# mLSTM products within a chunk and for the state in three rounded passes, heads 0 to 6, with single head buffers

## The chip, the cores and the metric

The kernel runs on one core of a Trainium2 chip. The metric is the device time of one execution in microseconds. A core has five engines that work side by side and meet through semaphores: TensorE (PE, with its weight loads PEld), VectorE (DVE), ScalarE (ACT), GpSimd (POOL) and SyncE (SP), which here only issues transfers.

## The reference, cut to what matters

One inference step of a backbone of two layers: layer 0 has an RG-LRU and a Fourier mixer, layer 1 a chunkwise bidirectional mLSTM with 8 heads, over 128 context and 1024 latent tokens. The change lies in the mLSTM; per head and direction, over chunks of 128 tokens:

```python
def step(carry, xs):
    C, n, m = carry
    ...
    s = jnp.einsum('bhtd,bhsd->bhts', qc, kc) * jnp.exp(dmat - m_row[..., None])
    num = (jnp.einsum('bhts,bhsv->bhtv', s, vc)
           + w_inter[..., None] * jnp.einsum('bhtd,bhdv->bhtv', qc, C))
    den = jnp.sum(s, axis=-1) + w_inter * jnp.einsum('bhtd,bhd->bht', qc, n)
    hc = num / jnp.maximum(jnp.abs(den), jnp.exp(-m_row))[..., None]
    ...
    C_new = decay[..., None, None] * C + jnp.einsum('bhs,bhsd,bhsv->bhdv', wk, kc, vc)
    n_new = decay[..., None] * n + jnp.einsum('bhs,bhsd->bhd', wk, kc)
    return (C_new, n_new, m_new), hc
```

After it y = sigmoid(o) * h * silu(z), the output projection, and the residual. All is float32.

## The kernel before

Every large product of the kernel is made of three TensorE passes of float32 operands rounded to a shorter form (fp32r): a high part (the value rounded, written by ScalarE) and a low part (the value less its high part, written by VectorE) of each side, and high times high, high times low, low times high are summed in PSUM. `project` (line 120) does so for a tile of 128 output columns and all 1152 tokens, in 8 channel blocks k of nine matmuls of 384 columns. In the mLSTM only the projections are rounded; the small products of a head are float32 matmuls, each of which stands in the trace as two records.

The mLSTM (line 2507) is a loop over j = 0 to 8. Turn j projects q (job 0) and k (job 1) of head j and, woven into these two jobs, does head h = j - 1; turn 8 projects the output gates of head 7 and the first output products instead. Queues run in the order in which they are written. On TensorE a turn from j = 2 on is (line 2803): job 0 with the transposes of k (`turn_k`, line 2730) before block 0, the scores (line 2732) before block 2, the transposes of the finished rows of head h - 1 (`turn_h`, line 2744) before block 5; then step 0; then job 1 with steps 1 to 7, one before each block from 1 on; then step 8. In turn 1 the transposes stand before block 1, the scores before block 3, and no rows are turned. Step s (line 2748) makes for both directions the state product of a chunk (line 2765, `KW` times `V`, not in step 8), the numerators within the chunk (line 2772, `DM` times `V`) and from step 1 on the carried part (line 2774, `QW` times the state `C`). `V` has a column of ones, so a product has 257 columns.

Step 0 waits for `p_ready` (scores weighed), the weighed k rows, V and, from head 1 on, `post_out`: all five parts of `finish_y` of head h - 1, as steps and turned rows share PSUM banks.

ScalarE in a turn (line 2844): high part of the weights of job 1 (line 2847), 18 weighings of k rows into `KW` (line 2841), evacuation of q_t after job 0 (line 2856), the next weights, the exponential of the next head's `DM` (line 2831), evacuation of k_t after job 1 (line 2858), with which the turn ends.

VectorE (line 2977): low part of the weights of job 1 (line 115), head scalars, `weigh_scores` (six instructions of line 2916, then the carry product `QW` times q, line 2921, then `p_ready`), `finish_y` of head h - 1 (line 2932, five parts), step 0, the low part of the next weights, and steps 1 to 8 with one of four exponent passes for the next head (line 2897) behind each of steps 1 to 4. A step is two state updates (line 2949), three tiny instructions for the denominator (lines 2955 to 2957) and two scalings of rows (lines 2960, 2963).

SP (line 2650) issues for a turn, after step 8 of the head before: the carry rows `QW`, the state, the gate of head h, the next `DM` and V, the weights, and, among the weights, the store of y and of the context state. q_t, k_t, V and the gate have two buffers each, one a parity of heads. GpSimd has nothing to do in the mLSTM. Its finish_y in the RG-LRU phase (lines 684 and 689) has four instructions a channel block, in pairs of 128 and 1024 columns; line 326 is the low part of an output weight, done by VectorE or GpSimd.

## Time and profile before

| | |
|---|---|
| time, median of 3 runs | 1972.46 us (1972.31 to 1972.96) |
| time of the profiled execution | 1972.35 us |
| its span, first to last instruction | 1970.8 us |
| TensorE busy | 1940.2 us, 98% |
| VectorE busy | 1189.1 us, 60% |
| ScalarE busy | 736.2 us, 37% |
| GpSimd busy | 112.1 us, 6% |
| the mLSTM's heads, from head 0's first transpose to the last steps | about 1325 to 1770 us of the span |

A row of the order of time merges like instructions that follow each other: "x4" is four records, the first number is the start of the first, the second the time to the end of the last. A TensorE record contains a fixed latency that overlaps the next one, so the price of a pass is read from start to start and not from its length. Consecutive ScalarE or VectorE records overlap by some 0.1 us in the same way. What stands in brackets at a row's end is the engine's idle time ahead of it and what ended that.

### The profile page before, as it was taken

Reading aid. Unit: us, or ns where it says so; the run is one execution under the profiler, and the core shown is the slowest. Engines: PE = TensorE matmul, PEld = TensorE weight load, DVE = VectorE, ACT = ScalarE, POOL = GpSimd, SP = SyncE. Lnnn points to the kernel's source line nnn. Section 1 sums busy time; section 2 is a strip of 40 time slices with the busy share of each in tenths; the row PEclk is TensorE's granted clock in tenths of the full one; section 3 lists DMA queues with packets and bytes.
Section 4 is the critical chain, followed back from the end, with each engine's and each line's share of the span. In section 5 each row is a group of like instructions: output and inputs, shape, how many; then the busy total and the mean of one; then the engine's idle time right before and its main releaser. Section 6 shows DMA issues by size and latency. Waiting matters only on the chain.

```text
span 1970.8 us, 28968 instructions
## 1 busy us (share of the span) xinstructions
PE 1940.2 (98%) x11964; PEld 1817.0 (92%) x11964; DVE 1189.1 (60%) x1855; ACT 736.2 (37%) x1084; POOL 112.1 (6%) x121
## 2 busy tenths in 40 slices
PE   6999999999999999999999999999999999999998
PEld 4999999999998888899999999999999999998887
DVE  5688888544654376777666544426767666454344
ACT  6677775222234355343333322322111222324322
POOL 0032312000020000010010000000000000000000
PEclk9999999999999999999999999999999999999999
DMA  8212211633235554132222233271444444525554
GB/s 313 70 50 67 64 52 49 240 132 121 90 99 173 178 166 150 58 103 68 68 79 76 68 113 96 77 232 56 140 143 153 153 153 153 113 82 185 179 171 144
DMA packets 247014, 240.01 MB, mean 122 GB/s; under 512 B 16296, under 2 KB 211936, under 8 KB 246768
## 3 DMA queue, kind: packets, MB, share of 16 engines
q1 hardware_dynamic: 242000, 225.63, 36.6%
q0 software_dynamic: 4736, 12.65, 1.8%
q8 instruction: 87, 1.43, 0.3%
q14 instruction: 31, 0.25, 0.1%
q10 hardware_dynamic: 160, 0.05, 0.0%
HBM read 189.63 MB, written 48.66 MB: 121 GB/s over the span
## 4 chain that ended last, share of the span: by engine, by line
PE 93%; ACT 2%; DVE 2%; DMA 1%; issue 1%; SPq 1%; DVEq 0%; ACTq 0%
PE psum_groups L132 33%; PE psum_groups L1288 20%; PE psum_groups L1968 8%; PE psum_extra L1968 6%; PE psum_groups L1978 5%; PE psum_extra L1978 3%; PE psum_groups L2772 3%; PE psum_extra L2765 3%; PE psum_groups L2774 3%; PE psum_groups L746 1%; PE psum_groups L1066 1%; PE psum_groups L1989 1%; PE psum_groups L150 1%; PE psum_groups L2732 1%; PE psum_groups L1055 1%; PE psum_extra L1080 1%
## 5 line engine op out<-in xcount | busy, mean ns | idle before, releaser
L1288 PE MATMUL psum_groups<-w_out,y_tile_hi 128*128 128x512 f32 x1008 | 317.5, 394 | 0.0
L132 PE MATMUL psum_groups<-h_hi,w_hi 128*128 128x384 f32 x1296 | 312.1, 348 | 1.0 <-ACT v_rest L2199 0.7
L132 PE MATMUL psum_groups<-h_lo,w_hi 128*128 128x384 f32 x1296 | 296.4, 336 | 0.0
L132 PE MATMUL psum_groups<-h_hi,w_lo 128*128 128x384 f32 x1296 | 296.3, 336 | 0.0
L132 PEld LDWEIGHTS psum_groups<-h_hi,w_hi 128*128 128x128 f32 x1296 | 230.6, 189 | 7.6 <-issue 3.3
L132 PEld LDWEIGHTS psum_groups<-h_lo,w_hi 128*128 128x128 f32 x1296 | 232.7, 188 | 0.0
L132 PEld LDWEIGHTS psum_groups<-h_hi,w_lo 128*128 128x128 f32 x1296 | 232.2, 188 | 0.0
L1288 PEld LDWEIGHTS psum_groups<-w_out,y_tile_hi 128*128 128x128 f32 x1008 | 189.6, 188 | 42.4
L1288 PE MATMUL psum_groups<-w_out,y_tile_lo 128*128 128x512 f32 x504 | 198.1, 393 | 0.0
L1288 PEld LDWEIGHTS psum_groups<-w_out,y_tile_lo 128*128 128x128 f32 x504 | 94.8, 188 | 20.9
L309 DVE TENSOR_TENSOR y_tile_lo<-y_tile_raw,y_tile_hi 128x512 fp32r<-128x512 f32 x126 | 80.0, 685 | 33.9 <-ACT y_tile_hi L305 33.5
L115 DVE TENSOR_TENSOR w_lo<-w_raw,w_hi 128x1024 fp32r<-128x1024 f32 x56 | 83.9, 1498 | 27.3 <-ACT w_hi L111 25.1
L326 DVE TENSOR_TENSOR w_out<-w_out_raw,w_out 128x1024 fp32r<-128x1024 f32 x28 | 34.2, 1223 | 88.6 <-ACT w_out L321 88.6
L2772 PE MATMUL psum_groups<-v_rows,decay_matrix 128*128 128x257 f32 x288 | 84.7, 380 | 0.0
L305 ACT ACTIVATE y_tile_hi<-y_tile_raw 128x512 fp32r<-128x512 f32 x126 | 72.5, 623 | 21.9 <-DMA y_tile_raw<-y_scratch 21.0
L2774 PE MATMUL psum_groups<-state,q_carry 128*128 128x257 f32 x256 | 76.3, 379 | 0.0
L111 ACT ACTIVATE w_hi<-w_raw 128x1024 fp32r<-128x1024 f32 x56 | 59.1, 1058 | 29.9 <-DMA w_raw<-in_w_in_o 17.5
L2949 DVE SCALAR_TENSOR_TENSOR state<-state,head_decay,psum_extra 128x257 f32<-128x257 f32 x112 | 49.0, 479 | 29.3 <-PE psum_extra L2765 27.0
L2765 PE MATMUL psum_extra<-v_rows,k_rows 128*128 128x257 f32 x256 | 65.9, 380 | 0.0
L2831 ACT ACTIVATE decay_matrix<-decay_matrix 128x2304 f32<-128x2304 f32 x8 | 17.0, 2127 | 121.1 <-DVEq L2899 121.1
L2772 PEld LDWEIGHTS psum_groups<-v_rows,decay_matrix 128*128 128x128 f32 x288 | 54.5, 190 | 7.7 <-DVE h_rows L2963 0.3
L2774 PEld LDWEIGHTS psum_groups<-state,q_carry 128*128 128x128 f32 x256 | 48.4, 189 | 7.1
(496 smaller groups left out, 3909.3 us busy)
## 6 DMA issues: line engine op xcount, KB each, us to landing
y_tile_raw<-y_scratch SPq DMA_DIRECT2D x126, 256.0 KB, 2.9
w_raw<-in_w_in_o SPq DMA_DIRECT2D x44, 512.0 KB, 10.1
w_raw<-in_w_in_e SPq DMA_DIRECT2D x32, 512.0 KB, 4.0
w_mod_rest<-in_w_mod SPq DMA_DIRECT2D x4, 4096.0 KB, 15.6
y_scratch<-mixed_y POOLq DMA_DIRECT2D x16, 576.0 KB, 3.2
v_rows<-value_scratch SPq DMA_DIRECT2D x8, 1152.0 KB, 13.4
y_scratch<-out_gate SPq DMA_DIRECT2D x8, 1152.0 KB, 14.3
w_out_raw<-in_w_out_e SPq DMA_DIRECT2D x16, 512.0 KB, 5.2
```

The lines of the kernel that those rows point to most:

```text
L111: act.activation(WHI[:, slot, :], WRAW[:, slot, :], ACT.Copy).then_inc(w_hi, 1)
L115: dve.tensor_tensor(WLO[:, slot, :], WRAW[:, slot, :], WHI[:, slot, :].bitcast(F32), ALU.subtract).then_inc(w_lo, 1)
L132: ins = pe.matmul(PS[:, group, j, 0:JW], w[:, slot, k * P:(k + 1) * P], h(k0 + k)[:, j * JW:(j + 1) * JW], start=start and k == 0 and m == ...
L305: act.activation(y_hi_at(l, n, c), y_raw_at(l, n, c), ACT.Copy).then_inc(yo_hi, 1)
L309: eng.tensor_tensor(y_lo_at(l, n, c), y_raw_at(l, n, c), y_hi_at(l, n, c).bitcast(F32), ALU.subtract).then_inc(yo_lo, 1)
L1288: ins = pe.matmul(bank(n), y, w[part], start=k == 0 and m == 0, stop=k == 2 * KC - 1 and m == 2)
L1968: ins = pe.matmul(BANKS[p][:, j, :], w[wn][:, k * P:(k + 1) * P], h[hn][:, k, j * JQ:(j + 1) * JQ], start=OPENS[p] and k == 0 and m == 0, ...
L1978: ins = pe.matmul(bank[:, i // 2, i % 2 * DV:(i % 2 + 1) * DV], h[hn][:, k, i * P:(i + 1) * P], w[wn][:, k * DV:(k + 1) * DV], start=opens ...
L2765: pe.matmul(KV[d][:, 0:DV1], KW[:, d, t * P:(t + 1) * P], V[q][:, t, :], start=True, stop=True).then_inc(kv_done, 1)
L2772: ins = pe.matmul(NUM[d][:, 0:DV1], DM[q][:, d, cols], V[q][:, t, :], start=True, stop=s == 0)
L2774: ins = pe.matmul(NUM[d][:, 0:DV1], QW[:, d, cols], C[(s - 1) % 2][:, d, :], start=False, stop=True)
L2949: dve.scalar_tensor_tensor(C[s % 2][:, d, :], C[(s - 1) % 2][:, d, :], DC[:, d, tiles[d]:tiles[d] + 1], KV[d][:, 0:DV1], ALU.mult, ALU.add ...
```

## The change

In heads 0 to 6 (`rounded(h)`) the state products and the numerators within a chunk become three passes of rounded parts; the carried part and head 7 stay float32. V gets one more column, of zeros (258). High parts lie in new buffers `VHI`, `KWHI`, `DMHI`; low parts are written over the values themselves (`VLO` on `V`, `KWLO` on `KW`, `DMLO` on `DM`). ScalarE makes all high parts: the first part of V at the turn's start, ahead of the weights, then, behind the weighing of k, k in two halves, the scores in three, and the second part of V. GpSimd makes the low parts of k, VectorE those of V and of the scores; the latter stand between the carry product and `p_ready`, and with that ahead of `finish_y`.

To make room, q_t, k_t, V and the gate have one buffer each. So the evacuation of q_t waits for `p_ready`, that of k_t for the scores; the gate of a head is loaded when the y before it is stored; and V of the next head is loaded in two parts, tiles 0 and 3 to 6 after step 6, tiles 1, 2, 7 and 8 after step 8. The first part is what step 0 and steps 3 to 6 use. On SP these loads stand at the end of a turn, ahead of the next turn's carry rows. The exponent passes on VectorE stand behind steps 1, 2, 4 and 5. The diff, cut to its core (the rest renames buffers, drops parities and makes the ones):

```diff
+        V_PARTS = (((0, 1), (3, 7)), ((1, 3), (7, 9)))
+        def rounded(h):
+            return h < H - 1
...
+            def load_values(j, part):
+                for t0, t1 in V_PARTS[part]:
+                    sp.dma_start(V[:, t0:t1, 0:DV], v_dram[j, t0 * P:t1 * P].rearrange("(t p) c -> p t c", p=P)
+                                 ).then_inc(v_in[part][0], 16)
...
                 if qkv and ml:
-                    sp.wait_ge(*((y_out, h * 16 - 16) if post else (d_args, 1)))
-                    load_gate(h, 1 - p)
+                    if not post:
+                        sp.wait_ge(d_args, 1)
                     load_weights_of(j, p)
...
-                if qkv:
-                    sp.dma_start(V[p][:, :, 0:DV], v_dram[j].rearrange("(t p) c -> p t c", p=P)).then_inc(v_in[0], 16)
+                    for part in range(2):
+                        load_values(0, part)
...
+                if qkv and ml:
+                    if post:
+                        sp.wait_ge(y_out, h * 16)
+                    load_gate(h)
+                    for part, s in enumerate((6, 8)):
+                        multiplied(sp, h, s)
+                        load_values(j, part)
...
             pool.wait_ge(new_m_out, 32)
+            for h in range(H - 1):
+                for d in range(2):
+                    pool.wait_ge(kw_hi, 2 * h + d + 1)
+                    pool.tensor_tensor(KWLO[:, d, :], KW[:, d, :], KWHI[:, d, :].bitcast(F32), ALU.subtract).then_inc(kw_lo, 1)
...
                     pe.wait_ge(p_ready, h + 1)
-                    k_rows_out(pe, h)
-                    pe.wait_ge(*since(v_in, 16 * (h + 1)))
+                    if rounded(h):
+                        pe.wait_ge(kw_lo, 2 * h + 2)
+                    else:
+                        k_rows_out(pe, h)
                     if post:
                         pe.wait_ge(post_out, h * 5)
+                if s < 2:
+                    if rounded(h):
+                        pe.wait_ge(v_lo, 4 * h + 2 * s + 2)
+                    else:
+                        pe.wait_ge(*since(v_in[s], 32 * (h + 1)))
...
+                def products(bank, left, left_hi, left_lo, t, stop):
+                    if not rounded(h):
+                        return pe.matmul(bank[:, 0:DV1], left, V[:, t, 0:DV1], start=True, stop=stop)
+                    for m, (x, v) in enumerate(((left_hi, VHI), (left_hi, VLO), (left_lo, VHI))):
+                        ins = pe.matmul(bank[:, 0:DVP], x, v[:, t, :], start=m == 0, stop=stop and m == 2)
+                    return ins
...
-                        pe.matmul(KV[d][:, 0:DV1], KW[:, d, t * P:(t + 1) * P], V[q][:, t, :], start=True, stop=True
-                                  ).then_inc(kv_done, 1)
+                        products(KV[d], KW[:, d, cols], KWHI[:, d, cols], KWLO[:, d, cols], t, True).then_inc(kv_done, 1)
...
-                    ins = pe.matmul(NUM[d][:, 0:DV1], DM[q][:, d, cols], V[q][:, t, :], start=True, stop=s == 0)
+                    ins = products(NUM[d], DM[q][:, d, cols], DMHI[:, d, cols], DMLO[q][:, d, cols], t, s == 0)
...
+            def values_hi(h, part):
+                act.wait_ge(*since(v_in[part], 32 * (h + 1)))
+                for t0, t1 in V_PARTS[part]:
+                    act.activation(VHI[:, t0:t1, 0:DV], V[:, t0:t1, 0:DV], ACT.Copy).then_inc(v_hi, 1)
+
+            def k_rows_hi(h):
+                k_rows_out(act, h)
+                for d in range(2):
+                    act.activation(KWHI[:, d, :], KW[:, d, :], ACT.Copy).then_inc(kw_hi, 1)
+
+            def scores_hi(h, q):
+                if h:
+                    multiplied(act, h - 1, 8)
+                for r, (t0, t1) in enumerate(ROUNDS):
+                    act.wait_ge(ks_out, h * 3 + r + 1)
+                    w = slice(t0 * P, t1 * P)
+                    act.activation(DMHI[:, :, w], DM[q][:, :, w], ACT.Copy).then_inc(p_hi, 1)
...
                 if ml:
+                    if rounded(h):
+                        values_hi(h, 0)
                     w_split_hi(act, *pair(j, jobs(j)[0] + 1))
...
                     weigh_k(h)
+                    if rounded(h):
+                        k_rows_hi(h)
+                        scores_hi(h, 1 - p)
+                        values_hi(h, 1)
...
                     if n == 0:
-                        ins = act.activation(by_bank(QT[p][:]), group, ACT.Copy, scale=float(DK) ** -0.5)
+                        if ml:
+                            act.wait_ge(p_ready, h + 1)
+                        ins = act.activation(by_bank(QT[:]), group, ACT.Copy, scale=float(DK) ** -0.5)
                     elif n == 1:
-                        ins = act.activation(by_bank(KT[p][:]), group, ACT.Copy)
+                        if ml:
+                            act.wait_ge(ks_done, h * 6 + 6)
+                        ins = act.activation(by_bank(KT[:]), group, ACT.Copy)
...
                 dve.wait_ge(carry_in, h * 32 + 32)
-                ch.link(dve.tensor_tensor(QW[:], QW[:], QT[q][:].unsqueeze(1).to_broadcast([P, 2, T]), ALU.mult))
+                ch.link(dve.tensor_tensor(QW[:], QW[:], QT[:].unsqueeze(1).to_broadcast([P, 2, T]), ALU.mult))
                 dve.wait_ge(ks_out, h * 3 + 3)
+                if rounded(h):
+                    for r, (t0, t1) in enumerate(ROUNDS):
+                        dve.wait_ge(p_hi, h * 3 + r + 1)
+                        w = slice(t0 * P, t1 * P)
+                        ins = dve.tensor_tensor(DMLO[q][:, :, w], DM[q][:, :, w], DMHI[:, :, w].bitcast(F32), ALU.subtract)
+                    ch.link(ins)
                 dve.sem_inc(p_ready, 1)
...
+            def values_lo(h, part):
+                for n, (t0, t1) in enumerate(V_PARTS[part]):
+                    dve.wait_ge(v_hi, 4 * h + 2 * part + n + 1)
+                    dve.tensor_tensor(VLO[:, t0:t1, 0:DV], V[:, t0:t1, 0:DV], VHI[:, t0:t1, 0:DV].bitcast(F32), ALU.subtract
+                                      ).then_inc(v_lo, 1)
...
                 elif qkv:
+                    values_lo(h, 0)
                     split(1)
                     head_scalars(h)
                     weigh_scores(h, q)
                     if post:
-                        finish_y(h - 1, p)
+                        finish_y(h - 1)
+                    values_lo(h, 1)
                     steps(0)
                     split(2)
-                    for s in range(1, 8):
-                        steps(s)
-                        if s < 5:
-                            exponents(j, p, (s - 1,))
-                    steps(8)
+                    steps(1)
+                    exponents(j, p, (0,))
+                    steps(2)
+                    exponents(j, p, (1,))
+                    steps(3, 4)
+                    exponents(j, p, (2,))
+                    steps(5)
+                    exponents(j, p, (3,))
+                    steps(6, 7, 8)
```

## Rows read from the trace of the kernel before

**Rows 1.** Busy us by stretch, one head: five engines; granted clock, DMA share.

```profile
1425.31:1477.28 51.97, 51.97 (x290) 49.15 (x289) 35.47 (x82) 11.14 (x24) 0.00 (x0) 1.00 0.47 145
```

**Rows 2.** TensorE in order of time, in a step: start us, us, line, operation.

```profile
1398.51 1.03 PE L2765 MATMUL psum_extra<-v_rows,k_rows 128*128 128x257 f32 x4
...
1401.64 0.69 PE L132 MATMUL psum_groups<-h_lo,w_hi 128*128 128x384 f32 x3
...
1402.69 1.03 PE L2765 MATMUL psum_extra<-v_rows,k_rows 128*128 128x257 f32 x4
```

**Rows 3.** TensorE in order of time, V projection: ends of 54 intervals.

```profile
1196.02 0.28 PE L1978 MATMUL psum_groups<-w_hi,h_lo 128*128 128x256 f32 x1
...
1202.47 0.28 PE L1978 MATMUL psum_extra<-w_hi,token_sum_lo 128*128 128x256 f32 x1
```

**Rows 4.** TensorE, ScalarE, VectorE in order of time, at one head; [idle before].

```profile
1425.31 0.60 PE L2730 MATMUL psum_groups<-ident,k_t 128*128 128x128 f32 x4
...
1442.95 1.03 PE L2765 MATMUL psum_extra<-v_rows,k_rows 128*128 128x257 f32 x4
...
1423.77 1.13 ACT L2858 ACTIVATE k_t<-psum_groups 128x1152 f32<-128x1152 f32 x1 [9.15 <-PE psum_groups L132]
1424.80 1.05 ACT L111 ACTIVATE w_hi<-w_raw 128x1024 fp32r<-128x1024 f32 x1
1425.94 2.17 ACT L2841 ACTIVATE k_rows<-psum_groups,token_scalars 128x128 f32<-128x128 f32 x8
1427.95 2.74 ACT L2841 ACTIVATE k_rows<-psum_extra,token_scalars 128x128 f32<-128x128 f32 x10
...
1430.65 3.25 DVE L2916 TENSOR_TENSOR decay_matrix<-decay_matrix,psum_groups 128x512 f32<-128x512 f32 x6 [2.16 <-PE psum_groups L2732]
1433.82 2.55 DVE L2921 TENSOR_TENSOR q_carry<-q_carry,q_t 128x2304 f32<-128x2304 f32 x1
1436.94 1.88 DVE L2932 SCALAR_TENSOR_TENSOR out_gate<-out_gate,psum_groups 128x512 f32<-128x512 f32 x3 [0.57 <-PE psum_groups L2744]
1438.74 1.01 DVE L2932 SCALAR_TENSOR_TENSOR out_gate<-out_gate,psum_extra 128x512 f32<-128x512 f32 x2
```

**Rows 5.** Groups by line and shape, ScalarE: xcount; busy us, mean ns.

```profile
L305 ACT ACTIVATE y_tile_hi<-y_tile_raw 128x512 fp32r<-128x512 f32 x126 | 72.5, 623 | 21.9 <-DMA y_tile_raw<-y_scratch 21.0
```

**Rows 6.** One line: xcount, ns min/median/max, first and last start us.

```profile
L115 DVE TENSOR_TENSOR w_lo<-w_raw,w_hi x56: 1212/1225/3430, 31.8 to 1725.1; 128x1024 fp32r<-128x1024 f32 x56
...
L326 POOL TENSOR_TENSOR w_out<-w_out_raw,w_out x4: 2371/2393/2940, 543.5 to 551.1; 128x1024 fp32r<-128x1024 f32 x4
```

**Rows 7.** VectorE, then GpSimd, in order of time, in the RG-LRU.

```profile
105.56 0.68 DVE L892 TENSOR_TENSOR gate_weights_lo<-gate_weights,gate_weights_hi 128x512 fp32r<-128x512 f32 x1
106.16 1.62 DVE L894 TENSOR_TENSOR xa_convolved_lo<-xa_convolved,xa_convolved_hi 128x1155 fp32r<-128x1155 f32 x1
107.70 3.42 DVE L115 TENSOR_TENSOR w_lo<-w_raw,w_hi 128x1024 fp32r<-128x1024 f32 x1
...
105.73 4.31 POOL L684 TENSOR_TENSOR tanh_then_state<-tanh_then_state 128x128 f32<-128x128 f32 x2 [31.24 <-DVE lru_final L928]
110.11 3.29 POOL L689 TENSOR_TENSOR mixed_y<-tanh_then_state,z_silu 128x128 f32<-128x128 f32 x2
```

**Rows 8.** Head 0: first transpose; line 2765, whose first start is step 0.

```profile
1324.97 0.60 PE L2730 MATMUL psum_groups<-ident,k_t 128*128 128x128 f32 x4
...
L2765 PE MATMUL psum_extra<-v_rows,k_rows x256: 377/380/383, 1339.0 to 1762.6; 128*128 128x257 f32 x128
```

**Rows 9.** DMA issues: names, queue, count, KB each, median us to landing.

```profile
q_carry<-gate_rows_latent SPq DMA_DIRECT2D x8, 1024.0 KB, 7.2
```

**Rows 10.** Busy us by stretch, near the start and at the end.

```profile
36.20:40.20 4.00, 3.97 (x12) 4.00 (x13) 3.44 (x4) 3.88 (x4) 0.00 (x0) 0.50 1.11 364
1965.40:1968.90 3.50, 0.00 (x0) 0.00 (x0) 2.18 (x4) 0.91 (x3) 0.00 (x0) 0.99 0.10 39
1968.90:1970.80 1.90, 0.00 (x0) 0.00 (x0) 0.00 (x0) 0.00 (x0) 0.00 (x0) 0.50 0.53 205
```

More of the change, by code:

```diff
@@ L2508, in mlstm @@
         z = [h_at]
-        by_parity = [(sb(f"q_t_{p}", [P, T], at=z), sb(f"k_t_{p}", [P, T], at=z)) for p in range(1)]
-        V0 = sb("v_rows_0", [P, NT, DV1], at=z)
-        DM0 = sb("decay_matrix_0", [P, 2, T], at=z)
+        VHI = sb("v_rows_hi", [P, NT, DVP], F32R, at=z)
+        KWHI = sb("k_rows_hi", [P, 2, T], F32R, at=z)
+        DMHI = sb("decay_matrix_hi", [P, 2, T], F32R, at=z)
+        assert z[0] >= h_at + EARLY * 8 * D + 4 * 2 * 2 * 4 * P
+        QT, KT = sb("q_t", [P, T], at=z), sb("k_t", [P, T], at=z)
+        VLO = sb("v_rows_lo", [P, NT, DVP], F32R, at=list(z))
+        V = sb("v_rows", [P, NT, DVP], at=z)
         last_at = list(z)
@@ L2514, in mlstm @@
         TZ = sb("z_tanh", [P, T], at=last_at)
-        G = [sb(f"out_gate_{p}", [P, 2 * T], at=z) for p in range(2)]
-        V1 = sb("v_rows_1", [P, NT, DV1], at=z)
-        by_parity.append((sb("q_t_1", [P, T], at=z), sb("k_t_1", [P, T], at=z)))
+        DMLO = [sb("decay_matrix_lo_0", [P, 2, T], F32R, at=list(z))]
+        DM0 = sb("decay_matrix_0", [P, 2, T], at=z)
+        G = sb("out_gate", [P, 2 * T], at=z)
         TOK = sb("token_scalars", [P, 3, 2, H, NT], at=z)
@@ L2729, in k_and_scores @@
                         if r < 3:
-                            ins = pe.transpose(dst, KT[q][:, cols], IDENT[:])
+                            ins = pe.transpose(dst, KT[:, cols], IDENT[:])
                         else:
-                            ins = pe.matmul(dst, KT[q][:, cols], QT[q][:, cols], start=True, stop=True,
+                            ins = pe.matmul(dst, KT[:, cols], QT[:, cols], start=True, stop=True,
                                             skip_group_check=True)
@@ L3005, in body @@
                     split(5)
+                    ch.link(dve.memset(V[:, :, DV:DV1], 1.0))
                     weigh_scores(h, q)
-                    finish_y(h - 1, p)
+                    finish_y(h - 1)
                     steps(0)
@@ L3033, in on_vector @@
             values_over(dve)
-            for p in range(2):
-                dve.memset(V[p][:, :, DV:DV1].rearrange("p t o -> p (t o)"), 1.0).then_inc(ones_ready, 1)
+            dve.memset(V[:, :, DV:DV1], 1.0)
+            ch.link(dve.memset(V[:, :, DV1:DVP], 0.0))
+            ch.link(dve.tensor_copy(VHI[:, :, DV:DVP], V[:, :, DV:DVP]))
+            dve.tensor_tensor(VLO[:, :, DV:DVP], V[:, :, DV:DVP], VHI[:, :, DV:DVP].bitcast(F32), ALU.subtract
+                              ).then_inc(ones_ready, 1)
             values_stored(dve)
@@ L3040, in on_vector @@
             dve.wait_ge(g_ready, 2)
-            finish_y(H - 1, 1, False)
+            finish_y(H - 1, False)
             wo_split_lo(dve, 1, 0, 5)
```

42 lines of the change are left out of this document (25 added, 17 removed).

## The prediction

> **What bounds the kernel now.** I read the busy time by stretch first. From one head's start to the next TensorE is busy 51.97 of 51.97 us at a granted clock of 1.00 (2.4 GHz), VectorE 35.47, ScalarE 11.14, GpSimd not at all [rows 1]. So in the eight heads of the mLSTM a nanosecond off TensorE's stream is a nanosecond off the end, as long as nobody makes TensorE wait; VectorE is the next engine. Then I read TensorE's order of time for the price of a product, then the places where GpSimd and VectorE subtract at the same moment, then the start of a head on three engines. Times written S + x count from a head's first transpose, S.
>
> **The products: what TensorE is spared.** An f32 product of 257 columns is two records. One step in the middle of a head lasts 1402.69 - 1398.51 = 4.18 us [rows 2] and holds nine rounded passes of 384 columns and six f32 products. Six rounded passes take 1402.69 - 1401.64 = 1.05 us, 0.175 each, so a product is (4.18 - 9 x 0.1755) / 6 = 0.433 us. What replaces it is three rounded passes of 258 columns, each with weights of its own. The nearest row is the V projection, with just that pattern at 256 columns: 54 passes from 1196.02 to 1202.47, 0.1194 each [rows 3]; two more columns at the slope to 384 ((0.1755 - 0.1194)/128) give 0.1203, three passes 0.361. Saved: 0.0725 a product. A rounded head has 16 state products and 18 within a chunk, 34; seven heads have 238: 238 x 0.0725 = **17.3 us**. Bounds: 0.068 (0.122 a pass) to 0.075, 16.2 to 17.9.
>
> The Trainium skill has another price: in "TensorE: Matmul & The Clock Gate", section "Back-to-back issue gap", N/2.4 + 2.5 ns, here 110 ns a pass. The row shows 119.4 at fewer columns; by the page 24.7 us would be saved, by the row 17.3, and the row decides.
>
> **What the parts cost the other engines.** Per rounded head: ScalarE rounds 2304 elements of each partition three times (V, k, scores); VectorE subtracts V in four and the scores in three instructions; GpSimd subtracts k in two of 1152. Sizes: ScalarE 0.62 us for 512 and 1.06 for 1024 [rows 4, 5], VectorE 1.22 for 1024 and GpSimd 2.39 for 1024 [rows 6], so 2.67 estimated for 1152. By the sums there is room: VectorE's 35.5 grow to about 41, ScalarE's 11 to about 17. What counts is the stretch from S to step 0, because step 0 now waits for all of it; in the head shown S is 1425.31 and step 0 comes at 1442.95, S + 17.64 [rows 4].
>
> **ScalarE to the first k half.** Before, k_t's evacuation starts 1.54 before S; step 8 loses two products' savings, 0.15, so it ends at S - 0.26. Behind it the first part of V is now rounded (256 and 1024 elements, 1.27 with the usual overlap of 0.1), then w_hi from S + 0.9 to 1.95, then the 18 weighings of k, 4.75 as now [rows 4], to S + 6.8. The first half of KWHI ends at S + 7.95 (1.13 for 1152 columns, as k_t's), and GpSimd starts at **S + 8.0**.
>
> **The collision.** GpSimd and VectorE have never both run here in the mLSTM. Where they do, in the RG-LRU, rows show the price [rows 7]. VectorE's w_lo, 1.22 alone, takes 3.42: it begins at 107.70 and ends at 111.12, 1.08 after GpSimd's first pair ends at 110.04. GpSimd's pair (128 then 1024 columns) takes 4.31, as its second waited for VectorE's 1155-column subtraction, which itself needed 1.62 (1.22 x 1155/1024 would be 1.38), since GpSimd's first had come in between two VectorE instructions that stood back to back. So two instructions with both inputs in SBUF do not overlap, each waits for the other's end, and they alternate. This is the first of seven such places, one a channel block, and the longest w_lo of the kernel is 3.43 [rows 6].
>
> In the new head everything after S + 8.0 has both inputs in SBUF. VectorE reaches the carry product (L2921) at S + 8.51 [rows 4]. Then: GpSimd's first half to 10.67; the carry product, 2.55 less the 0.14 that w_lo too saved by having been queued, to 13.1; GpSimd's second half, 2.6, to 15.7; the three low score parts, 1.08 + 1.14 + 0.33, to 18.25. Scores ready at S + 18.35. The order hardly matters: whoever goes first, the sum is the same while both queues are full, and the rounded scores are there by S + 11.5. finish_y stands behind it on VectorE, 1.88 + 1.01 less overlap = 2.81 [rows 4], and step 0 waits for its last part, as its banks hold the turned rows: S + 21.15, TensorE goes on at S + 21.25, a **wait of 3.6 us**. Heads 1 to 6 have it: 21.6. Head 0 has no finish_y, but also no turn ahead of step 0, which comes at 1339.0 - 1324.97 = S + 14.0 [rows 8]: 18.45 - 14.0 = 4.4. Sum **26.0 us**.
>
> **Late next, and covered parts.** After the wait step 0's VectorE work comes behind the second V part (1.37), to about S + 25; step 1's numerators come at about the same time, and moving the exponent passes to steps 1, 2, 4 and 5 leaves one step without any in the middle. I cost this at nothing; bounds 0 to 0.3 a head. The first V subtraction, 1.6, lies in the 2.16 that VectorE sits idle before the scores [rows 4]. q_t's single buffer: its evacuation waits for the scores too, done by S + 19.5, before job 1 at S + 22.7. On SP's queue two loads of V now stand ahead of the carry rows, which land 7.2 after issue [rows 9]; with 0.5 MB ahead about S + 10, just under the collision. The first V load is issued after step 6, 7 us ahead of S; 640 KB must land in 6.5, and 1024 KB of carry rows take 7.2. Nothing, with a bound of 1 us a head. The gate's load now waits for the store of y; both are done long before finish_y wants them. Head 7 and the output are unchanged but for a small memset.
>
> **Sum.** The profiled execution: span 1970.8, time 1972.35, 0.1 under the median 1972.46. 1972.35 - 17.3 + 26.0 = **1981.0 us**. The wait per head that would eat the saving is 17.3 / 7 = 2.5. With the wait 3.1 to 4.5 a head and the other bounds: 1976.5 to 1988.
>
> **Rivals.**
> The collision stays off the path (say GpSimd does not hold up these VectorE forms). Then the scores are ready by S + 13.8, finish_y ends at S + 16.6, under 17.64; the whole 17.3 remain: 1955. For it: no trace of the kernel shows L2921's form beside GpSimd. Against: w_lo is the same operation on the same places, and was held seven times. 12 in 100.
> VectorE runs its three low parts in one go, ahead of GpSimd's second half: finish_y beside that half, TensorE at S + 18.6, a wait of 1.0 in six heads and 4.4 in head 0: -17.3 + 10.4, 1965.5. Against: GpSimd came in between back-to-back instructions. 12 in 100.
> The clock falls in the waits. After the last matmul (1965.3) the granted clock is 0.99 for 3.5 us, then 0.50, which is 1.2 GHz; and from 36.2 to 40.2, after sparse work, 12 passes take the 4 us of 23 [rows 10], 1.8 lost. If every wait did that: 7 x 1.8 = 12.6, 1994. My waits are 3.6 to 4.4, at the edge. 10 in 100. The Trainium skill says in "TensorE: Matmul & The Clock Gate", section "HAM oscillation — how this bites in real kernels", that a gap in each turn of a loop is paid with a cold clock each time; the end of the trace agrees for one gap of over 3.5 us, and no loop here shows it.
> V lands late, and ScalarE's whole chain with it: 1 us a head, 1988. 6 in 100.
> The passes cost the page's 110 ns: 1973.6. The 54 passes speak against it; 2 in 100.
>
> **How the numbers follow.** The forecast has 58 in 100, of which 50 above 1976.4 and 8 under it. 0.2% (3.9 us) is about what a measurement of this kernel can tell from no change. Slower: 50 + 10 + 6 = 66. Same: 8 + 2 = 10. Faster: 24. The range leaves out the 1955 and half of the clock's case (every wait or nearly so), 17 in 100: 1963 to 1990; the forecast's own is 1976.5 to 1988.
>
> **What the trace after would show.** Right: rounded passes of 258 columns every 0.12 us; TensorE idle about 3.6 us before step 0 in heads 1 to 6, ended by VectorE's finish_y, and about 4.4 in head 0, ended by the low scores; GpSimd's two subtractions at some 2.7 and 5 us; the carry product at 4.6 instead of 2.55; no waits in steps 1 to 8. Wrong: a carry product of 2.55 beside a running GpSimd, TensorE without idle time there, a granted clock under 1.00 after a wait, or ScalarE waiting for V at the head's start.

## The result and the profile after

The changed kernel takes 1994.40 us (median of 4 runs, 1991.73 to 1994.86) beside 1972.71 us for the kernel before (1972.31 to 1975.13): a ratio of 1.0104 [1.0088, 1.0120], 21.7 us slower. The direction of the forecast is right, its 1981.0 and the end of its range, 1990, are not. The profiled execution lasted 1994.03 us.

From the page of the changed kernel, its span and the busy time of each engine:

```profile
span 1992.5 us, 29624 instructions
PE 1934.1 (97%) x12202; PEld 1822.4 (91%) x12202; DVE 1247.3 (63%) x1907; ACT 781.5 (39%) x1147; POOL 160.9 (8%) x135
```

TensorE is busy 6 us less than before in a span 21.7 us longer, so some 28 us of idle time are new. Its waits say where most of it lies (engine, line waited at, releaser: us in total, times, longest):

```profile
PE psum_extra L2798 <- DVE out_gate L3018: 21.9, 6, 3.8
...
PE psum_extra L2798 <- DVEq L3003: 4.0, 1, 4.0
```

L2798 is the three passes of a product, and the instruction that waits is the first of step 0: seven waits, one in each rounded head, 25.9 us. Six are ended by the last part of `finish_y` (L3018), the one of head 0 by the release behind the low score parts (L3003). The forecast was 26.0, but reckoned from start to start: without a wait step 0 would begin at S + 17.64, in head 0 at S + 14.0. Counted like that the seven waits are 27.1 us, since a wait in the profile begins only at the end of the last record.

Busy us by stretch, head 0, head 1 and head 2, from a head's first transpose to the next one's; the last three columns are granted clock, DMA share and GB/s:

```profile
1324.67:1377.59 52.92, 48.91 (x298) 47.69 (x296) 41.21 (x79) 17.65 (x34) 7.60 (x2) 0.94 0.32 56
1377.59:1432.39 54.80, 51.23 (x324) 49.98 (x323) 43.29 (x89) 17.63 (x34) 7.66 (x2) 0.97 0.55 138
1432.39:1487.21 54.82, 51.24 (x325) 49.98 (x323) 43.27 (x89) 17.65 (x34) 7.67 (x2) 0.97 0.57 137
```

Where [rows 1] had 51.97 us, all busy, at a clock of 1.00, a head now has 54.8. TensorE waits 3.58 of them in head 2, which leaves 51.24 busy; the forecast was 51.97 less 2.47, 49.5. And the clock is 0.97, in head 0 0.94. So most of the products' saving is not to be seen in the busy time: a second loss stands beside the wait.

One head in order of time, ScalarE, GpSimd, VectorE, TensorE; S is 1432.39:

```profile
1431.00 1.13 ACT L2927 ACTIVATE k_t<-psum_groups 128x1152 f32<-128x1152 f32 x1 [4.40 <-PE psum_groups L132]
...
1439.00 2.22 ACT L2893 ACTIVATE k_rows_hi<-k_rows 128x1152 fp32r<-128x1152 f32 x2
...
1440.25 7.67 POOL L2736 TENSOR_TENSOR k_rows_lo<-k_rows,k_rows_hi 128x1152 fp32r<-128x1152 f32 x2 [47.15 <-ACT k_rows_hi L2893]
...
1442.75 2.63 DVE L2995 TENSOR_TENSOR q_carry<-q_carry,q_t 128x2304 f32<-128x2304 f32 x1 [1.76 <-DMA q_carry<-gate_rows_latent]
1445.41 5.07 DVE L3001 TENSOR_TENSOR decay_matrix_lo<-decay_matrix,decay_matrix_hi 128x1024 fp32r<-128x1024 f32 x3
1450.69 1.88 DVE L3018 SCALAR_TENSOR_TENSOR out_gate<-out_gate,psum_groups 128x512 f32<-128x512 f32 x3 [0.22 <-DVE decay_matrix_lo L3001]
1452.49 1.01 DVE L3018 SCALAR_TENSOR_TENSOR out_gate<-out_gate,psum_extra 128x512 f32<-128x512 f32 x2
...
1449.50 0.69 PE L132 MATMUL psum_groups<-h_hi,w_lo 128*128 128x384 f32 x3
1453.77 0.35 PE L2798 MATMUL psum_extra<-v_rows_hi,k_rows_hi 128*128 128x258 f32 x1 [3.58 <-DVE out_gate L3018]
```

This is the forecast's chain: GpSimd starts at S + 7.86 (8.0), the low score parts end at S + 18.1 (18.25), `finish_y` at S + 21.1 (21.15), TensorE goes on at S + 21.38 (21.25). GpSimd's pair takes 7.67 where two alone take 2 x 2.65, and the low score parts take 5.07 where they take 2.70 alone.

Then TensorE after that wait, in order of time, and the same stretch with the granted clock of each us:

```profile
1454.67 0.28 PE L2798 MATMUL psum_groups<-v_rows_lo,decay_matrix_hi 128*128 128x258 f32 x1
...
1455.13 0.42 PE L2798 MATMUL psum_groups<-v_rows_lo,decay_matrix_hi 128*128 128x258 f32 x1
1455.35 0.42 PE L2798 MATMUL psum_groups<-v_rows_hi,decay_matrix_lo 128*128 128x258 f32 x1
1455.57 1.16 PE L132 MATMUL psum_groups<-h_hi,w_hi 128*128 128x384 f32 x3
1456.53 1.16 PE L132 MATMUL psum_groups<-h_lo,w_hi 128*128 128x384 f32 x3
...
1458.38 0.28 PE L2798 MATMUL psum_extra<-v_rows_hi,k_rows_hi 128*128 128x258 f32 x1
1458.50 0.28 PE L2798 MATMUL psum_extra<-v_rows_lo,k_rows_hi 128*128 128x258 f32 x1
```

```profile
1453.77:1454.77 1.00, 1.00 (x8) 1.00 (x9) 1.00 (x3) 0.00 (x0) 0.00 (x0) 1.00 0.36 147
1454.77:1455.77 1.00, 1.00 (x7) 1.00 (x6) 0.61 (x2) 0.00 (x0) 0.00 (x0) 0.56 1.00 415
1455.77:1456.77 1.00, 1.00 (x4) 1.00 (x4) 0.86 (x4) 0.00 (x0) 0.00 (x0) 0.50 1.00 392
...
1457.77:1458.77 1.00, 1.00 (x7) 1.00 (x7) 0.76 (x1) 0.00 (x0) 0.00 (x0) 0.74 0.53 134
```

In this head TensorE comes back at 2.4 GHz, does nine passes 0.12 us apart, and then, with work in hand and busy the whole time, falls to 1.2 GHz: the passes stand 0.21 to 0.22 apart, and three projection passes take 0.96 instead of 0.53. At 1458.4 it is back at 2.4 GHz. Work thus takes 1.8 times as long for some 3.4 us, which costs about 1.5.

The other six waits have such a stretch too, but the fall does not come at the same place. Read in quarters of a us, it comes 1.3 us after step 0's start in head 1, 1.1 in head 2, then 0.7, 0.5 and 0.3, and 0.2 us ahead of it in head 6, whose first pass already runs at 1.2 GHz:

```profile
1672.50:1673.50 1.00, 0.00 (x1) 0.03 (x1) 1.00 (x3) 0.00 (x0) 0.00 (x0) 0.92 0.00 0
1673.50:1674.50 1.00, 1.00 (x5) 1.00 (x6) 0.94 (x2) 0.00 (x0) 0.00 (x0) 0.50 0.35 143
```

In head 0 it comes 0.7 us ahead of step 0 and the low clock lasts 6.8 us, at a price of about 2.7. The Trainium skill has this in "TensorE: Matmul & The Clock Gate", section "HAM oscillation — how this bites in real kernels": a gap in each turn of a loop is paid with a slow clock each time. The trace agrees for these waits, 7 of 7; shorter waits further down are not all paid like that.

So the account from the trace is -17.3 for the products, +27.1 of waits, and 6 x 1.5 + 2.7 = 11.7 for the clock: +21.5, where the spans differ by 21.7.

### The profile page after: what moved, and what is told of

Same layout as the page of the kernel before. It is cut to its first block, busy times and chain, and to the rows that moved or that the text cites. A ratio compares the mean times of both kernels' runs of the same rounds, so it can differ in the third digit from the quotient of the medians.

```text
span 1992.5 us, 29624 instructions
## 1 busy us (share of the span) xinstructions
PE 1934.1 (97%) x12202; PEld 1822.4 (91%) x12202; DVE 1247.3 (63%) x1907; ACT 781.5 (39%) x1147; POOL 160.9 (8%) x135
## 4 chain that ended last, share of the span: by engine, by line
PE 87%; DVE 6%; DMA 3%; ACT 2%; issue 1%; SPq 1%; ACTq 0%; DVEq 0%
PE psum_groups L132 29%; PE psum_groups L1288 19%; PE psum_groups L1968 8%; PE psum_extra L1968 6%; PE psum_groups L1978 5%; PE psum_extra L1978 3%; PE psum_groups L2815 3%; DMA q_carry<-gate_rows_latent 3%; PE psum_groups L2798 2%; PE psum_extra L2798 2%; DVE decay_matrix_lo L3001 2%; PE psum_groups L746 1%; PE psum_groups L1066 1%; DVE q_carry L2995 1%; PE psum_groups L1989 1%; PE psum_groups L150 1%
## 5 line engine op out<-in xcount | busy, mean ns | idle before, releaser
L2736 POOL TENSOR_TENSOR k_rows_lo<-k_rows,k_rows_hi 128x1152 fp32r<-128x1152 f32 x14 | 48.9, 3513 | 552.9 <-ACT k_rows_hi L2893 552.9
L3035 DVE SCALAR_TENSOR_TENSOR state<-state,head_decay,psum_extra 128x257 f32<-128x257 f32 x112 | 49.0, 480 | 30.3 <-PE psum_extra L2796 18.4
L2798 PE MATMUL psum_extra<-v_rows_hi,k_rows_hi 128*128 128x258 f32 x112 | 33.3, 297 | 25.9 <-DVE out_gate L3018 21.9
L1968 PE MATMUL psum_groups<-h_hi,w_lo 128*128 128x288 f32 x240 | 51.4, 295 | 0.0
L1968 PE MATMUL psum_groups<-h_hi,w_hi 128*128 128x288 f32 x240 | 51.4, 295 | 0.0
```

What stands on the lines that cost most here:

```text
L1968: ins = pe.matmul(BANKS[p][:, j, :], w[wn][:, k * P:(k + 1) * P], h[hn][:, k, j * JQ:(j + 1) * JQ], start=OPENS[p] and k == 0 and m == 0, ...
L2736: pool.tensor_tensor(KWLO[:, d, :], KW[:, d, :], KWHI[:, d, :].bitcast(F32), ALU.subtract).then_inc(kw_lo, 1)
L2798: ins = pe.matmul(bank[:, 0:DVP], x, v[:, t, :], start=m == 0, stop=stop and m == 2)
L3035: dve.scalar_tensor_tensor(C[s % 2][:, d, :], C[(s - 1) % 2][:, d, :], DC[:, d, tiles[d]:tiles[d] + 1], KV[d][:, 0:DV1], ALU.mult, ALU.add ...
```

## The experiments

All edits are to the changed kernel; each time has the kernel before, on the same chip, beside it. My theory: the collision makes the wait, as forecast, and the falls of the clock make the 13 us that the forecast lacks. The rivals: the passes save less than the rows said, or the work behind step 0 became late.

### e1_warm: TensorE kept busy in the wait

```diff
                     job(0, {0: turn_k, 2: scores, 5: turn_before} if post else {1: turn_k, 3: scores})
+                    if rounded(h):
...
+                        for _ in range(22 if post else 30):
+                            ins = pe.matmul(PX[:, 1, 256:512], H2HI[:, 0, 0:P], H2HI[:, 0, 0:256], start=True, stop=True,
+                                            skip_group_check=True)
...
                     do_step(0)()
```

> TensorE does rounded passes of 256 columns into an unused half bank while it would wait for step 0 (30 in head 0, 22 in heads 1 to 6, some 2.6 to 3.6 us); their results are not used. Nothing that step 0 waits for changes, so it should start where it does now, S + 21.2. Theory (the sum of collision waits, 26.0, less the saving, 17.3, plus half clock after each wait, 13.0): the granted clock stays at 1.00 after step 0's start and the 13 us go: 1981.4, between 1979 and 1984. Rival (the clock reading is a by-product; the steps are slower for another reason, the passes' weight loads or step 0's VectorE work): 1994 as before, whatever the clock reads.

Measured: 1982.42 us (1982.09 to 1983.14) beside 1972.88, ratio 1.0048 [1.0031, 1.0065]. TensorE in order of time at head 2, a head as one stretch, and its waits at step 0:

```profile
1445.96 2.79 PE L2849 MATMUL psum_extra<-h_hi 128*128 128x256 f32 x22
1449.70 0.36 PE L2798 MATMUL psum_extra<-v_rows_hi,k_rows_hi 128*128 128x258 f32 x1 [0.95 <-DVE out_gate L3028]
```

```profile
1449.70:1503.24 53.54, 52.36 (x345) 51.22 (x346) 42.78 (x90) 17.64 (x32) 5.31 (x2) 1.00 0.57 140
```

```profile
PE psum_extra L2798 <- DVE out_gate L3028: 6.4, 6, 1.2
```

Step 0 starts at S + 21.37 (S is 1428.33 here), 3.74 us after the first of the new passes, which follows the projection at once (1445.96 to 1449.70), so the wait is as long as ever; only what TensorE does in it is different. The edit also makes the last part of `finish_y` wait for these passes (lines left out above), but that part has no idle time ahead of it. About 1 us of idleness stays, the clock is 1.00, and no fall follows any of the seven waits. The transfers are not the cause of the fall either: one us after step 0's start they run at full share in both kernels, 1.00 in the changed one as its clock falls, and here, at full clock,

```profile
1450.70:1451.70 1.00, 1.00 (x9) 1.00 (x8) 0.86 (x4) 0.00 (x0) 0.00 (x0) 1.00 1.01 419
```

From head 0's first transpose to head 7's this kernel takes 370.66 us and the changed one 382.21: the seven falls cost 11.6. The medians agree: the passes give back 12 us, and the kernel is 9.5 us slower than before instead of 21.7. The sum of the forecast, -17.3 + 26.0 = +8.7, is what a kernel whose clock holds shows, to within 0.9. The theory stands; a loss in the passes or behind step 0 has at most that 0.9 to itself.

### e4_no_low: the products without the collision and without the wait

```diff
-            for h in range(H - 1):
-                for d in range(2):
-                    pool.wait_ge(kw_hi, 2 * h + d + 1)
-                    pool.tensor_tensor(KWLO[:, d, :], KW[:, d, :], KWHI[:, d, :].bitcast(F32), ALU.subtract).then_inc(kw_lo, 1)
...
-                    for m, (x, v) in enumerate(((left_hi, VHI), (left_hi, VLO), (left_lo, VHI))):
+                    for m, (x, v) in enumerate(((left_hi, VHI), (left_hi, VLO), (left_hi, VHI))):
...
-                        ins = dve.tensor_tensor(DMLO[q][:, :, w], DM[q][:, :, w], DMHI[:, :, w].bitcast(F32), ALU.subtract)
```

> Left out: the low parts of k and of the scores; the third pass takes the high parts again, so TensorE's passes stay three of 258 columns. This measures the saving alone. Theory: finish_y ends by S + 16, nothing waits, 1972.5 - 17.3 = 1955.2, between 1954 and 1957, and TensorE has no idle time in heads 0 to 6. Rival (the carry rows, which land at S + 10.4 behind the loads of V, hold step 0 by themselves): each us past S + 17.6 adds 6 to 7, with 2 us a head 1969.

Measured: 1954.49 us (1953.85 to 1955.63) beside 1972.88, ratio 0.9908 [0.9891, 0.9924], 18.4 us faster. A head as one stretch:

```profile
1382.72:1432.19 49.47, 49.47 (x326) 48.50 (x325) 38.32 (x87) 17.64 (x32) 0.00 (x0) 1.00 0.62 157
```

No wait and no fall: 51.97 - 49.47 = 2.50 us a head is the price of the passes, where the forecast had 34 x 0.0725 = 2.47. The term was right, and everything that the changed kernel loses comes from what these two low parts cause. Of the 18.4, seven heads by 2.50 make 17.5. The other 0.9 lies ahead of the change in the profiled executions: head 0's first transpose comes at 1324.03, in the kernel before at 1324.97.

### e2_finish_first: `finish_y` ahead of the low score parts

```diff
                 ch.link(dve.tensor_tensor(QW[:], QW[:], QT[:].unsqueeze(1).to_broadcast([P, 2, T]), ALU.mult))
+
+            def scores_lo(h, q):
                 dve.wait_ge(ks_out, h * 3 + 3)
...
                     if post:
                         finish_y(h - 1)
+                    scores_lo(h, q)
                     values_lo(h, 1)
```

> finish_y stands ahead of the three low score parts on VectorE, so that it runs beside GpSimd's second half (one SBUF input) and not after the collisions. Theory: lock-step ends at S + 18.4 as before, finish_y is inside it, step 0 at S + 18.6, a wait of 1.0 in heads 1 to 6, no half clock there; head 0 as now (4.0 and about 3 of clock): 1972.5 - 17.3 + 6 + 7 = 1968, between 1965 and 1972. Rival (VectorE's work between S and step 0 is simply too long, in whatever order): wait 3.6 and 1994.

Measured: 1973.45 us in the median of ten runs, but from 1965.75 to 1978.63, beside 1972.88; ratio 1.0005 [0.9992, 1.0019]. The execution that was profiled is the shortest, 1965.75. Its GpSimd and VectorE in order of time at head 2, and TensorE's waits at step 0:

```profile
1433.90 7.67 POOL L2736 TENSOR_TENSOR k_rows_lo<-k_rows,k_rows_hi 128x1152 fp32r<-128x1152 f32 x2 [42.83 <-ACT k_rows_hi L2893]
...
1436.42 2.59 DVE L2995 TENSOR_TENSOR q_carry<-q_carry,q_t 128x2304 f32<-128x2304 f32 x1 [1.80 <-DMA q_carry<-gate_rows_latent]
1439.05 1.88 DVE L3020 SCALAR_TENSOR_TENSOR out_gate<-out_gate,psum_groups 128x512 f32<-128x512 f32 x3
...
1441.78 2.69 DVE L3003 TENSOR_TENSOR decay_matrix_lo<-decay_matrix,decay_matrix_hi 128x1024 fp32r<-128x1024 f32 x3
```

```profile
PE psum_extra L2798 <- DVEq L3005: 8.6, 7, 4.0
```

`finish_y`, which reads PSUM, now runs beside GpSimd's second half, at its usual 1.88 and 1.01, and the low score parts find GpSimd done and take 2.69. The wait is 0.75 to 0.79 in heads 1 to 6, and after none of these does the clock fall; only head 0, which has no `finish_y` to put there, keeps 4.0 and its fall. So the collision's place in the queue, not its size, makes most of the wait. The spread I had not expected. The rows show a place for it: the carry product is released by its transfer at 1436.42, at about the moment at which GpSimd's first half ends (1433.90 + 2.6). If the rows land a little later, GpSimd is already in its second half, the carry product takes twice as long, and `finish_y` stands behind it. The four longest runs, 1977.81 us and more, have a mean granted clock of 0.994 to 0.996 on record, the shortest 0.999, which fits more falls of the clock in them. That the order makes the spread was a guess here; the next two runs tested it.

### e5_carry_first and e7_finish_and_carry_first: the carry rows issued earlier

```diff
                 if ml:
-                    spread(QW, 1, h, carry_in)
+                    if not post:
+                        spread(QW, 1, h, carry_in)
...
                     for part, s in enumerate((6, 8)):
                         multiplied(sp, h, s)
+                        if part:
+                            spread(QW, 1, j, carry_in)
                         load_values(j, part)
```

e5 has this edit alone, e7 has it together with that of e2.

> SP issues the next head's carry rows ahead of the second load of V, alone; nothing else differs from the changed kernel. They land some 2 us sooner than S + 10.4. Theory (step 0 waits for the sum of what the two engines do one after the other from S + 8.0, whatever the order, so a carry row that comes sooner only swaps the order): wait 3.6 and half clock as now, 1994, between 1991 and 1996. Rival (the late carry rows are a cause of their own): up to 1.8 us a head less and fewer falls of the clock, 1980 or less.

> finish_y ahead of the low score parts, and the carry rows ahead of the second load of V. Why did finish_y first alone come out between 1965.8 and 1978.6? Theory: its carry rows land within half a us of the end of GpSimd's first half; where they come later, GpSimd's second half goes first, finish_y comes too late to lie beside it, and the wait is 3.5 us with the fall of the clock. With the rows sooner the order is always the good one: 1966, all executions within 3 us, clock 0.998 or more. Rival (a wait of 0.75 us is enough for the clock to fall in some executions): the spread stays, 1966 to 1979.

Measured: e5 1992.70 us (1991.07 to 1993.56) beside 1972.66, ratio 1.0101 [1.0084, 1.0117]; e7 1966.68 us (seven runs, 1966.30 to 1967.55), ratio 0.9969 [0.9958, 0.9981]. GpSimd and VectorE of e5 in order of time:

```profile
1439.34 7.67 POOL L2739 TENSOR_TENSOR k_rows_lo<-k_rows,k_rows_hi 128x1152 fp32r<-128x1152 f32 x2 [47.15 <-ACT k_rows_hi L2896]
...
1440.07 4.38 DVE L2998 TENSOR_TENSOR q_carry<-q_carry,q_t 128x2304 f32<-128x2304 f32 x1
1444.49 5.07 DVE L3004 TENSOR_TENSOR decay_matrix_lo<-decay_matrix,decay_matrix_hi 128x1024 fp32r<-128x1024 f32 x3
```

In e5 the carry product no longer waits for its transfer but for GpSimd's first half, 4.38 in place of 1.76 idle and 2.63, and the low parts meet the second half as before: the same end, waits of 3.55 to 3.58 in heads 1 to 6 and a fall after each of the seven. The other order is in the changed kernel, in its heads 3 and 6, of which this is head 3:

```profile
1495.06 5.31 POOL L2736 TENSOR_TENSOR k_rows_lo<-k_rows,k_rows_hi 128x1152 fp32r<-128x1152 f32 x2 [47.14 <-ACT k_rows_hi L2893]
...
1497.76 5.02 DVE L2995 TENSOR_TENSOR q_carry<-q_carry,q_t 128x2304 f32<-128x2304 f32 x1 [1.96 <-DMA q_carry<-gate_rows_latent]
1502.82 2.70 DVE L3001 TENSOR_TENSOR decay_matrix_lo<-decay_matrix,decay_matrix_hi 128x1024 fp32r<-128x1024 f32 x3
```

The first half ends at about 1495.06 + 2.65 = 1497.71, and the carry rows release the carry product at 1497.76: some 0.05 us late, GpSimd's second half has begun. In head 2 the product was there at 1442.75, some 0.15 us ahead of the first half's end at 1442.90, and went next. In head 3 GpSimd is not held up (5.31), the carry product pays 5.02 and the low parts nothing (2.70), and the wait is 3.80 against 3.58. With everything queued ahead of `finish_y` the order hardly matters. With `finish_y` ahead of the low parts it does, since behind a carry product of 5.02 it has no GpSimd work left to run beside. e7 shows it: with the carry rows always there, the spread of 12.9 us is 1.25.

The Trainium skill says in "SBUF — State Buffer", section "SBUF: two separate sides", that GpSimd and a VectorE instruction with two SBUF inputs shut each other out of one shared pair of ports, each for its whole instruction. Both orders agree, 2.55 alone in the kernel before against 5.02 for the same carry product, and `finish_y`, with one input in PSUM, ran at its usual time in e2.

### e3_k_low_vector: GpSimd left out

```diff
-                    pool.tensor_tensor(KWLO[:, d, :], KW[:, d, :], KWHI[:, d, :].bitcast(F32), ALU.subtract).then_inc(kw_lo, 1)
...
+                if rounded(h):
+                    for d in range(2):
+                        dve.wait_ge(kw_hi, 2 * h + d + 1)
+                        dve.tensor_tensor(KWLO[:, d, :], KW[:, d, :], KWHI[:, d, :].bitcast(F32), ALU.subtract
+                                          ).then_inc(kw_lo, 1)
                 dve.wait_ge(carry_in, h * 32 + 32)
```

> The low parts of k are made by VectorE (two instructions of 1152, some 2.6 us, ahead of the carry product), GpSimd does nothing. Theory (what costs is that the two engines hold each other up, 2.67 + 2.6 us of GpSimd's time): VectorE has 2.6 us more to do and is done sooner, finish_y ends at about S + 19.0: wait 1.4 in heads 1 to 6, 2.2 in head 0, no half clock: 1972.5 - 17.3 + 8.4 + 2.2 = 1966, between 1963 and 1970. Rival (VectorE is overloaded and GpSimd was a relief): the wait grows by 2.6 to 6.2 a head, 2012 or more.

Measured: 1972.49 us (ten runs, 1970.98 to 1974.61) beside 1972.88, ratio 1.0000 [0.9990, 1.0009], where I had expected 1966. The wait is 1.82 to 1.90 in heads 1 to 6 and 2.24 in head 0, so 0.4 longer a head than I had summed: 2.6 us. VectorE does k's two halves in 2.62 us, and the kernel is still 22 us faster than the changed one, in which GpSimd's help costs more than it takes off. Two waits of this kernel, in heads 3 and 4, and the two stretches that begin at their ends:

```profile
1496.54 0.35 PE L2794 MATMUL psum_extra<-v_rows_hi,k_rows_hi 128*128 128x258 f32 x1 [1.83 <-DVE out_gate L3019]
...
1548.09 0.35 PE L2794 MATMUL psum_extra<-v_rows_hi,k_rows_hi 128*128 128x258 f32 x1 [1.83 <-DVE out_gate L3019]
```

```profile
1496.54:1548.09 51.55, 49.72 (x324) 48.47 (x324) 43.17 (x92) 17.66 (x33) 0.00 (x0) 1.00 0.58 146
1548.09:1601.22 53.13, 51.23 (x324) 49.97 (x324) 43.31 (x92) 17.72 (x33) 0.00 (x0) 0.97 0.57 142
```

Two waits of 1.83 us, one followed by a head of 51.55 at a clock of 1.00, the other by a fall and a head of 53.13. Of the 1.58 between them 0.07 is a longer wait at the end (1.90), so the fall costs 1.5. That a wait this short can bring one was new, and gave the next two runs.

### e9_warm_14 and e10_warm_7: less and less work in the wait

```diff
-                        for _ in range(22 if post else 30):
+                        for _ in range(14 if post else 17):
```

This is e9 against e1; e10 has 7 and 10.

> As the kernel with passes in the wait, but fewer: 14 in heads 1 to 6 and 17 in head 0, so that TensorE then sits idle some 1.9 us ahead of step 0. What was unexpected is how sure the fall of the clock is at idle stretches of 3.6 to 4.0 (7 of 7), while at 0.9 to 1.2 none fell and at 1.8 one of seven. Theory (the longer the idle stretch, the more often it falls): 0 to 2 falls of 1.7 us each: 1984, between 1982 and 1987. Rival (any work in the wait prevents it): 1982.

> The same with 7 passes (10 in head 0), idle some 2.8 us ahead of step 0. Theory (the longer, the more often): 3 to 6 falls, 1987 to 1993. Rival (any work in the wait prevents it): 1982. Third (a stretch under 3.5 us never does it, and the one fall at 1.8 had another cause): 1982 too, with no fall in the trace.

Measured: e9 1989.93 us (1989.57 to 1991.43) beside 1972.78, ratio 1.0089 [1.0073, 1.0106]; e10 1993.11 us (1992.11 to 1995.86), ratio 1.0102 [1.0086, 1.0119]. Step 0 in heads 1 and 2 of e9, and the stretches from there:

```profile
1398.60 0.36 PE L2798 MATMUL psum_extra<-v_rows_hi,k_rows_hi 128*128 128x258 f32 x1 [2.22 <-DVE out_gate L3028]
...
1451.89 0.36 PE L2798 MATMUL psum_extra<-v_rows_hi,k_rows_hi 128*128 128x258 f32 x1 [1.91 <-DVE out_gate L3028]
```

```profile
1398.60:1451.89 53.29, 51.38 (x337) 50.24 (x338) 44.25 (x90) 17.64 (x32) 7.67 (x2) 1.00 0.56 141
1451.89:1506.70 54.81, 52.91 (x337) 51.77 (x338) 43.69 (x90) 17.64 (x32) 7.66 (x2) 0.97 0.54 137
```

Here the longer wait, 2.22, brings no fall, and the shorter, 1.91, brings one, at 1.52 us. Both expectations for e9, 1984 and 1982, were too low: four of its seven waits are followed by a fall, about 6 us, and the profiled execution came to head 0's step 0 some 2 us late (1344.98 against 1342.92) for a reason ahead of the mLSTM, probably its clock from 20 to 60 us, 0.90 in the first half of that and 0.93 in the second, where the changed kernel has 1.00. A fall follows all seven waits of e10, where I had expected three to six; its time lies just past the end of the range. Counting the wait ahead of step 0 in the profiled executions:

| idle time left in the wait, us | where | falls |
|---|---|---|
| 0.73 to 0.79 | e2, e7, heads 1 to 6 | 0 of 12 |
| 0.46 to 1.18 | e1; e8, head 0 | 0 of 8 |
| 1.82 to 2.24 | e3 | 1 of 7 |
| 1.88 to 2.22 | e9 | 4 of 7 |
| 2.73 to 2.96 | e10; e6, head 0 | 8 of 8 |
| 3.55 to 4.03 | changed kernel, e5; e2 and e7, head 0 | 16 of 16 |

So the fall comes with the length of the wait, but the length alone does not decide it: around 2 us it is open. What else does, these runs do not settle. In e3 the same work lies around five waits of 1.82 or 1.83 us and one of them is followed by a fall, which leaves the moment; and in e10 as in the changed kernel the fall does not keep to the wait but comes 0.2 us or more sooner from head to head: in e10 from 1.5 us after step 0's start in head 0 to 0.2 in head 6. That is an argument and not a test.

### e6_combined and e8_combined_warm: a version that is faster than both

e6 is e7 with the first part of the next head's V rounded ahead of the evacuation of k_t, which takes it off the chain to the k halves; e8 adds filler passes to head 0 alone.

```diff
                 if ml:
-                    if rounded(h):
-                        values_hi(h, 0)
                     w_split_hi(act, *pair(j, jobs(j)[0] + 1))
...
                     group = PS[:, group_of(j, n), :, 0:JW]
+                    if n == 1 and rounded(j):
+                        values_hi(j, 0)
                     projected(act, *pair(j, n))
```

```diff
+                    if not post:
+                        k_rows_out(pe, h)
+                        for _ in range(20):
+                            pe.matmul(PX[:, 1, 256:512], H2HI[:, 0, 0:P], H2HI[:, 0, 0:256], start=True, stop=True,
+                                      skip_group_check=True)
                     do_step(0)()
```

> Both of these, and ScalarE rounds the next head's first V part ahead of k_t's evacuation and not behind it, so that everything from the weighing of k on is 1.27 us earlier. Theory: the two engines are done at S + 17.1, step 0 finds all ready, no wait in heads 1 to 6; head 0 waits 3.0 and loses some 1.5 to half clock: 1972.9 - 18.4 (the saving as measured with no low parts) + 4.5 = 1959, between 1957 and 1963. Rival (V lands too late for ScalarE, k_t's evacuation is late and TensorE waits at the head's start): 1 us a head more, 1966.

> The combined kernel with 20 rounded passes of 256 columns (2.4 us, results not used) on TensorE where head 0 waits for step 0. Theory: the wait stays 3.0, the clock does not fall in head 0: 1.5 us less than the combined kernel, 1957.5. Rival (nothing falls in head 0 anyway, or the passes delay step 0): as the combined kernel or up to 1 us more.

Measured: e6 1959.46 us (1959.12 to 1960.61) beside 1972.66, ratio 0.9933 [0.9916, 0.9949]; e8 1958.25 us (1957.84 to 1958.56), ratio 0.9926 [0.9910, 0.9943]. TensorE's waits of e6 in heads 0 to 6, those of 0.3 us and more:

```profile
PE psum_extra L2801 <- DVEq L3008: 3.0, 1, 3.0
PE psum_groups L2761 <- DVE h_rows L3051: 0.7, 1, 0.7
PE psum_groups L2759 <- ACT k_t L2930: 0.3, 1, 0.3
```

With step 0's condition met in time in heads 1 to 6, the collision is still there and costs nothing. e8 fills head 0's wait and saves the fall there, 1.2 us between the medians. The change as made is 1% slower than the kernel before; with the low score parts, the carry rows and V's first part queued elsewhere it is 0.7% faster.

## Why the forecast was wrong, step by step

- **The products**, 17.3: right. e4 shows 2.50 us a head where the rows said 2.47, and the passes stand 0.12 apart. The rival of 110 ns a pass falls with that. The Trainium skill, in "TensorE: Matmul & The Clock Gate", section "Back-to-back issue gap", gives the formula behind it for a single matmul in isolation and not for a stream with weight loads.
- **ScalarE's chain to S + 8.0**: right, S + 7.86. V lands in time.
- **The collision**: right in its mechanism and size. Whole instructions alternate, and the sum is kept in both orders, to 0.23. The carry product shows the 4.6 that was forecast in head 0 only (4.54): from head 1 on its rows land at about S + 10.4 and not at S + 10, so it is idle first and then takes 2.6 to 2.9 us, or about 5 in heads 3 and 6. That this changes nothing in the end was foreseen; that the rows land within some tenths of a us of GpSimd's change of halves was not. The rival without a collision falls with the 5.02 of the carry product beside GpSimd. The rival in which the three low parts run ahead of GpSimd's second half falls too: where they meet it they take 5.07.
- **The wait**, 26.0: measured 27.1 from start to start, 25.9 as idle time. It is 4.2 instead of 4.4 in head 0 and 3.7 to 4.0 instead of 3.6 behind it.
- **Late next**, nothing with up to 0.3 a head: right, nothing to be seen above 0.2 (a head of e1, 53.38 in the mean of five, is e4's 49.47 plus 3.7 to 4.0 ahead of step 0, and some 0.1).
- **The clock**: here the forecast failed. The case stood there, with its mechanism and almost its price, 12.6; the falls cost 11.6. But it had 10 in 100, and the sum held nothing for it. The reason I gave was that waits of 3.6 to 4.4 us are "at the edge", and the edge was one row: 3.5 us at 0.99 after the last matmul, then 0.50 [rows 10]. From one row I made a length up to which a wait is free, and took waits on that edge to be free too. That row shows a stretch with no work behind it. In the changed kernel work follows, and in five of the seven heads the fall comes after it has begun; e10 shows a fall 7 of 7 times after waits under 2.9 us. The other row of the same group, 36.20 to 40.20, half clock in a stretch in which TensorE was busy after sparse work, spoke for this, and I used it for a price only. Waits of 3.6 to 4.4 in each of seven heads lay at or above the only fall that I had; the fall should have been the likeliest case, and the forecast 1994. That this case's 1994 is so near the time measured is partly luck: its price was 1.0 too high and the waits 1.1 too low.
- **The range** left out half of this case, and so ended at 1990.

## What to carry to other kernels

When a change makes a wait on TensorE, price the wait and the slow clock behind it: here 3.7 us of waiting cost 5.2, and waits of 2 us already cost 1.5 more in some turns. Work that has to be done under a shared resource is best queued behind work that does not need it: moving `finish_y` ahead of three subtractions, with the transfer in front made early enough, turned a loss of 21.7 us into a gain of 6.0, and taking the rounding of V's first part off the chain as well made it 13.2. Handing an instruction to an idle engine is no help where it takes its turn at the same place: left on VectorE, k's low parts made the kernel 22 us faster than on GpSimd. With `finish_y` first and the carry rows in time, the parts on GpSimd do little harm; that order with the parts on VectorE was not run.

## What the runs showed of the hardware that I had not expected

TensorE's clock fell to 1.2 GHz around the end of a wait, mostly when TensorE was already busy again (nine passes later in head 2), for some 3.4 us and at a price of about 1.5 us each time (6.8 and 2.7 in head 0); after waits of 1.8 to 2.2 us it fell in five of fourteen. Twenty-two passes whose results nobody uses, put into the wait, prevented it: 12 us for work that does nothing.

And a transfer that lands some tenths of a us earlier or later can choose between two orders of the same instructions: e2's ten runs lie 12.9 us apart, and those of e7, where it lands in time, 1.25. Only the shortest run of e2 was profiled, so the longer ones are explained by e7 and the rows above, and not seen.
